# Which event releases the weight loads that overwrite the mixer's and the router's ring units

**Profiler page.** The page is one execution under the profiler, slowest core; times in us unless marked ns, Lnnn a source line. Parts: engine busy times, 40 slices in busy tenths (PEclk is TensorE's granted clock), DMA queues, the critical chain, the costliest instruction groups (busy, mean ns, idle before and its releaser), DMA issues.

```text
span 348.2 us, 9551 instructions
## 1 busy us (share of the span) xinstructions
PE 301.8 (87%) x4283; PEld 245.3 (70%) x4283; DVE 88.6 (25%) x242; ACT 68.7 (20%) x153; POOL 44.0 (13%) x61
## 2 busy tenths in 40 slices
PE   0499992379999999999999999999999999987380
PEld 0288992269999999999999999999854445432120
DVE  0231656940020202020202020202021101101695
ACT  1254551001121212121212121211121101110141
POOL 4000010221020202020202020202022111110033
PEclk9999985559999999999999999999999999999785
DMA  7999999998999999999999999999999999983905
GB/s 235 401 420 423 421 419 423 354 280 303 328 393 351 418 360 417 377 411 372 415 369 408 361 401 337 418 372 418 370 413 368 377 381 421 415 338 150 409 8 241
DMA packets 21709, 126.16 MB, mean 362 GB/s; under 512 B 3135, under 2 KB 4175, under 8 KB 8864
## 3 DMA queue, kind: packets, MB, share of 16 engines
q1 hardware_dynamic: 17040, 111.94, 82.1%
q0 software_dynamic: 3904, 10.94, 9.2%
q10 hardware_dynamic: 720, 2.62, 2.2%
HBM read 118.42 MB, written 9.70 MB: 368 GB/s over the span
## 4 chain that ended last, share of the span: by engine, by line
PE 80%; DMA 11%; DVE 5%; ACT 1%; issue 1%; SPq 0%; POOL 0%; POOLq 0%; DVEq 0%; ACTq 0%
PE bank L1055 29%; PE bank L1052 18%; PE bank L1046 16%; DMA ring<-in_pool_w 4%; PE bank L1032 4%; PE bank L946 4%; PE bank L979 3%; DMA ring<-expert_parts 2%; DMA gx<-normed_rows,slots 2%; DMA expert_parts<-yrow,half_slots 2%; PE bank L1040 2%; PE bank L961 2%; PE bank L962 1%; ACT gx L485 1%; DVE h L912 1%; DVE h L904 1%
## 5 line engine op out<-in xcount | busy, mean ns | idle before, releaser
L1055 PE MATMUL bank<-ring,x_in 128*32 128x128 f32 x960 | 110.6, 276 | 0.0
L1052 PE MATMUL bank<-ring,x_in 128*32 128x384 f32 x960 | 109.3, 494 | 0.0
L1055 PEld LDWEIGHTS bank<-ring,x_in 128*32 128x32 f32 x960 | 104.3, 111 | 0.4
L817 DVE COPY yrow<-bank 32x128 f32<-32x128 f32 (+2 forms) x46 | 18.5, 402 | 142.3 <-PE bank L1055 103.0
L1055 PE MATMUL bank<-ring,act_in 128*32 128x128 f32 x480 | 54.0, 273 | 0.0
L1052 PE MATMUL bank<-ring,act_in 128*32 128x384 f32 x480 | 53.4, 486 | 0.0
L1055 PEld LDWEIGHTS bank<-ring,act_in 128*32 128x32 f32 x480 | 52.4, 110 | 0.0
L1046 PE MATMUL bank<-ring,x_in 128*32 128x256 f32 x768 | 44.4, 381 | 1.7 <-DMA ring<-in_w_up 1.7
L1052 PEld LDWEIGHTS bank<-ring,x_in 128*32 128x32 f32 x960 | 37.8, 111 | 3.1 <-issue 1.7
L1046 PEld LDWEIGHTS bank<-ring,x_in 128*32 128x32 f32 x768 | 24.3, 110 | 17.7 <-DMA ring<-in_w_up 2.5
L564 ACT ACTIVATE yrow<-bank 32x128 f32<-32x128 f32 (+2 forms) x46 | 16.5, 359 | 67.1 <-PE bank L1055 47.3
(11 more groups left out here) (132 smaller groups left out, 212.3 us busy)
## 6 DMA issues: line engine op xcount, KB each, us to landing
ring<-in_w_gate SPq DMA_DIRECT2D x32, 1024.0 KB, 13.2
ring<-in_w_up SPq DMA_DIRECT2D x32, 1024.0 KB, 14.9
ring<-in_w_down SPq DMA_DIRECT2D x32, 1024.0 KB, 16.2
ring<-expert_parts SPq DMA_DIRECT2D x4, 1024.0 KB, 9.5
h<-in_x ACTq DMA_DIRECT2D x4, 512.0 KB, 12.1
ring<-in_x_t SPq DMA_DIRECT2D x4, 512.0 KB, 16.1
normed_rows<-ring POOLq DMA_DIRECT2D x4, 512.0 KB, 9.6
out<-h SPq DMA_DIRECT2D x4, 512.0 KB, 2.6
```

The lines of the kernel that those rows point to most:

```text
L817: ins = v.tensor_copy(yrow[rows_, e % 2, cols], src)
L1052: pe.matmul(dst[j * TILE:(j + 1) * TILE, 0:THREE], of_tile(j), w[:, 0:THREE], start=start, stop=stop)
L1055: last = pe.matmul(dst[CAP:P, j * QUARTER:(j + 1) * QUARTER], of_tile(j), w[:, THREE:HALF], start=start and j == 0, stop=stop, skip_group_ ...
```

**Timings so far.**

| | before |
|---|---|
| median of three runs | 349.17 us |
| profiled execution, time / span | 349.98 / 348.2 us |
| PE busy | 301.8 us (87%) |
| DMA, mean rate over the span | 362 GB/s of 126.16 MB |
| queue of SyncE and ScalarE loads (q1) | 111.94 MB, 82.1% of 16 engines |
| issue to landing, median: gate, up, down loads | 13.2, 14.9, 16.2 us |
| chain that ended last | PE 80%, DMA 11%, DVE 5% |

**Computes.**

```python
hn = rmsnorm(h, mix_norm[i])
h = h + pool_mixer(hn, pool_w[j], pool_scale[j])      # window means, 4 groups of 256 channels
hn = rmsnorm(h, ffn_norm[i])
h = h + hier_moe(hn, ...)
return rmsnorm(h, final_norm)

# hier_moe
gsel = jnp.argmax(gl, axis=-1)                        # one of 4 groups
vals, idx = lax.top_k(el_sel, TOP_K)                  # two of its 4 experts
...
    hg = jnp.einsum('td,edf->tef', xt, w_gate[es])
    hu = jnp.einsum('td,edf->tef', xt, w_up[es])
    act = jax.nn.silu(hg) * hu * comb[:, es, None]
    y = y + jnp.einsum('tef,efd->td', act, w_down[es])
```

**Patch.** Only waits of SyncE ahead of weight loads change. The load into unit 9 waited for the projection, that into 11 for the mixer's last matmuls, that into 14 for the logits, and that into 16 for the stored rows. Now the load into unit 9, and with it all that follow in SyncE's order, waits for the stored rows and the logits, and the load into unit 12 waits for the first gather to have landed (`BAND + 1` is 12). The load into unit 16 still waits for the order of the visits. Nothing is added to or taken from the data moved or computed.

```diff
                 if u >= UNITS:
                     sp.wait_ge(used, u - UNITS + 1)
                 elif s == WP:
-                    sp.wait_ge(z_psum, NT)
-                elif s == BAND:
-                    sp.wait_ge(mix_done, NT)
-                elif s == XT:
+                    sp.wait_ge(rows_stored, 16 * NT)
                     sp.wait_ge(logits_done, 1)
-                elif s == ROWS:
-                    sp.wait_ge(rows_stored, 16 * NT)
+                elif s == BAND + 1:
+                    sp.wait_ge(gx_loaded[0], 16)
```

**Estimate beforehand.** The weight stream was taken to bound the end: about 10 us idle against 3.2 vanishing, stream later by 3 to 7 us, say 5, less 1 us ahead of use; 349.2 + 4 = 353.0 us, range 349.2 to 356.8.

**After the run.** Run time went up by 2.0%.

The kernel takes 355.82 us after the change (354.62 to 356.72, four runs) against 348.90 us before (348.28 to 349.62, four runs of the same chip): the ratio is 1.020, with a 95% interval from 1.0173 to 1.0227. The profiled execution took 356.17 us, with a span of 354.4 us.

What follows compares the result with a forecast made beforehand.

Steps and rivals of the forecast that it cites:

- the stream is the limit: Near the end, weight loads set the pace: they need 28.0 us to land, and TensorE waits 1.7 us for an up load.
- most of the idle DMA time isn't won back: From 100 us on DMA is full, so no idle time is left to recover the stream's delay of 3 to 7 us.
- the early start of the first expert: At 45 to 75 us, the gather lands in about 4 us instead of 7.5; the first expert starts some 3.5 us earlier.
- the idle time of DMA: DMA idles some 7 us until the last row store lands, then 2 to 3 around the gather; 3.2 us idle vanishes.
- what of it reaches the end: Stream ends 5 us later; last-but-one expert's down halves land 1 us ahead of use, so about 4 us reach the end.
- The strongest counter-case: After 68 us a deeper backlog moves at 424 GB/s, not 387, recovering by 100 us: about 346 us; chance of faster 0.13.

**Why the prediction was right in direction and range, and short in the sum.**

**The main cause.** The change makes the kernel slower because the weight stream sets the end, and the two new waits (the loads from unit 9 on for the stored rows and the logits, those from unit 12 on for the first gather) leave DMA partly idle from 45 to 75 us. From 45 to 100 us DMA moved 16.5 MB instead of 19.4; only 1.0 of the missing 2.9 MB was won back by 240 us; then TensorE waited 7.3 us for weights instead of 1.9, and the last scatter and all behind it came 6.2 us later in the profiled executions. The measured change is +6.9 us (355.8 against 348.9 us). The proof is that with 8 MB taken off the weight stream the kernel takes 344.32 us (344.19 to 344.63) with the old waits and 344.31 us (342.54 to 345.40) with the new ones, although the new waits leave DMA idle there too (busy share 0.51 from 45 to 65 us, against 1.02 with the old ones).

**Held: the stream is the limit, and most of the idle DMA time isn't won back.** The prediction read this from three signs in the kernel before: a DMA share of 1.01 from 100 to 240 us, loads that needed 28 us to land near the end, and a TensorE wait of 1.7 us for an up load. The runs bear it out, and show that it was even closer than read: taking 8 MB off the stream makes the kernel with the old waits 4.7 us faster. The 1.7 us wait itself was in the last expert, beside the chain that ended last; that chain paid for the stream at the last scatter, 6.8 us from its issue to the loads behind it, against 2.8 us with the lighter stream. Why the end is where it shows can be estimated from the rows: each of the last six experts holds TensorE for 11.6 us and needs 6.3 MB of weights, which is 541 GB/s, more than the 392 that DMA moves there.

**Held: the early start of the first expert gains nothing while the stream sets the end.** With only the first wait in place the first expert began at 73.9 us, 2.5 us later than with both waits, and the kernel was 3.3 us faster (352.6 against 355.8 us). After the whole change TensorE reached the last expert but one 1.3 us earlier than in the kernel before, at 286.1 instead of 287.4 us, and then lost this lead and 6.2 us more up to the last scatter.

**Missed: the size of that early start.** The prediction had the gather land in 4 us instead of 7.5 and the first expert begin 3.5 us earlier. The gather did land in 4.5 us, but the first expert began only 0.7 us earlier (71.4 against 72.1 us), in an execution whose router part ran 1.9 us later. TensorE itself is at the slot sums until 6 us after the first slot numbers and can't begin sooner. The prediction had not looked at what TensorE does just before. The only time to be won was its wait for the gather in the kernel before, 2.5 us. The execution of the kernel with the old waits and the lighter stream, whose router part ran as late, shows no such wait (first expert at 71.3 us). Nor was the backlog large: at the gather's issue in the kernel before, 26.4 MB had been asked for and 25.5 MB moved (394 GB/s over 64.6 us), which leaves an estimated 1 MB.

**Mis-sized: the idle time of DMA.** The prediction took about 10 us of idle time against 3.2 us that would vanish, 6.8 us net. From 45 to 65 us the busy share of DMA fell from 1.02 to 0.59, some 8 us. From 65 to 100 us it stayed at 0.91: the 3.2 us idle there did not vanish, they moved to the time in which the held loads wait for the gather. Net that is above 8 us. The loads behind the gather were issued at 71.0 us, where the prediction's terms (gather issued at 64.6 us, 4 us to land) make it 68.6; 1.9 us of the difference come from the router part that ran later in the profiled execution. No run separates what these 1.9 us cost.

**Mis-sized: what of it reaches the end.** From the 6.8 us net the prediction went down to a delay of 5 us for the stream, the middle of a range of 3 to 7 for which it gave no working, and took off 1 us, by which the last but one expert's down weights were said to land ahead of their use, so that 4 us were left and 353.0 us in all. The chain of the profiled executions moved by 6.2 us, from a last scatter at 312.2 us to one at 318.5 us, with nothing to take off. About 1 us of it stays open, as the 1.9 MB that are missing at 240 us make 4.9 us. These errors have the same sign, and so the sum was 4 us where 6.9 were measured. The range up to 356.8 us held it. That the 6.8 us net are close to the 6.9 measured is luck: the time idled was longer, and part of it was won back.

**The strongest counter-case.** It was that a deeper backlog moves faster, makes up the loss by 100 us and keeps the earlier start. Half of a mechanism is there: from 100 to 240 us DMA moved 394 GB/s instead of 387 at about the same busy share. It gave back 1.0 MB in 140 us, too little and too late, and the forecast itself had counted on nothing being won back.

**The sizes of the runs.** With the first wait (for the stored rows and the logits) alone DMA fell 1.0 MB behind by 100 us, and the kernel lost 3.5 us; with the second (for the gather) alone 3.0 MB and 6.6 us; with both 2.9 MB and 6.9 us. At 0.39 MB per us these are 2.6, 7.7 and 7.4 us: the first wait alone costs the least by either measure, and the other two are within 0.3 us of each other; the proportion fits only roughly. The profiled execution of the first case, the fastest of its four, was only 1.4 us behind that of the kernel before, which was the slowest of its own. About 1 us of the first case stays unexplained.

The Trainium skill, Perfetto Trace Analysis, Engine Utilization, says of a single core on trn2 that its 16 DMA engines bound it at about 435 GB/s in all. The traces here agree as far as they go: the kernel before moved 424 GB/s in the 20 us from 45 to 65 us, weights and stored rows, and no slice of its page goes above. An estimate from that page's figure: above the 387 GB/s that the kernel before moved while the experts ran, at most 48 GB/s would be left to win a loss back.

**What to carry to other kernels.**

Before transfers are held back so that a small urgent one gets through, ask whether the stream behind them has time in hand where it ends, not where it is held: a time from issue to landing that grows along the kernel (here 7 us at 90 us, 28 us at 270 us) and a first small wait for weights near the end say that it has none. Then most of the idle time of DMA, even 250 us earlier, is paid for at the end: here 2.9 MB, or 7.4 us of DMA, came out as 6.9 us. And see what the consumer of the urgent transfer is doing until then: here 4.5 instead of 7.5 us of gather were worth 0.7 us, because TensorE had other work until 71.5 us. The quickest proof of such a cause is to run both kernels with a part of the stream left out, and to see whether the difference goes away. And of two holds one can contain the other: here they cost 3.5 and 6.6 us alone, and 6.9 us together.

**What the runs showed of the hardware.**

**A gather isn't held up by the whole backlog.** From issue to landing the first gather took 4.5 us in the kernel after the change, with next to no loads pending, 7.5 us in the kernel before, with an estimated 1 MB pending and two loads issued 2.4 us behind it, and 9.3 us with the first wait alone, where seven loads had been issued from 8.5 us ahead of it on. In that last case 26.4 MB had been asked for by the gather's issue, and some 22.0 MB moved (379 GB/s for 45 us and 254 GB/s for 19.5 us), so an estimated 4.4 MB were pending, 10 us of DMA; behind all of it, and with some 4 us of its own, the gather would have landed after an estimated 14 us. The Trainium skill, DMA: Bandwidth & Descriptors, Queues, rings and completion order, says that each DMA engine takes turns, packet by packet, between the queues that have work for it.
**The projection has two speeds.** TensorE's projection took 12.4 us in the kernel before and with the first wait alone, and about 14 us (13.9 to 14.7) in the kernel after, with the second wait alone, and in both kernels with 8 MB less to load, each in its one profiled execution. One of these two has the old waits, so this isn't an effect of the change. The stretch from 18 to 21 us, first of the kernel before:

```profile
18.00:21.00 3.00, 3.00 (x15) 2.64 (x15) 1.48 (x8) 2.10 (x5) 0.00 (x0) 1.00 1.02 412
```

and of the kernel after:

```profile
18.00:21.00 3.00, 3.00 (x8) 2.36 (x7) 1.47 (x8) 1.24 (x3) 0.00 (x0) 1.00 1.01 408
```

TensorE runs 8 matmuls of the same kind in 3 us instead of 15, with the granted clock shown as 1.00 in both; before it lies, in both, a wait of 1.9 us for the scaled pooling weights. This makes the router part 1.9 us later. What it costs at the end isn't shown. The kernel with the old waits and 8 MB less to load has it and loses nothing that can be seen. Where loads wait for the gather it makes the hold 1.9 us longer: with the second wait alone DMA is idle in that time. So up to 1.9 us of the 6.6 and 6.9 us may be its part, if the kernel before runs at the faster speed more often; how often each kernel does, no trace shows. What sets it was not tried.
